# Hybrid decoder trunk on one core: order of the projection blocks, of the convolution taps and of the weights' low halves

**Profile.** One profiled execution on the slowest core, in us unless ns is written; L12 is line 12 of the kernel. 1 busy time (PEld: TensorE's weight loads), 2 busy tenths in 40 slices (PEclk: granted clock), 3 DMA queues, 4 the chain that ended last, 5 costly groups with the idle time before them and its releaser, 6 DMA issues.

```text
span 1041.7 us, 33608 instructions
## 1 busy us (share of the span) xinstructions
PE 889.8 (85%) x10073; PEld 656.3 (63%) x10074; DVE 730.7 (70%) x1057; ACT 486.3 (47%) x929; POOL 353.7 (34%) x368
## 2 busy tenths in 40 slices
PE   4999999999559999379999998999879996898910
PEld 3999999999138888346666665656445663555500
DVE  5389888988882332777878886878558783575848
ACT  6511111000452222247777776767547673565723
POOL 1422222200340000035666664646335551444510
PEclk8999999999779998589999999999889998989865
DMA  7811110000154332965949999999999999999976
GB/s 252 305 41 41 60 40 0 9 12 2 59 204 155 113 110 97 385 240 212 384 154 367 408 408 407 407 407 408 407 406 407 407 407 408 406 407 407 406 288 276
DMA packets 85303, 268.69 MB, mean 258 GB/s; under 512 B 12440, under 2 KB 20816, under 8 KB 85280
## 3 DMA queue, kind: packets, MB, share of 16 engines
q1 hardware_dynamic: 77504, 251.47, 62.6%
q0 software_dynamic: 7776, 16.94, 4.5%
HBM read 249.74 MB, written 22.94 MB: 262 GB/s over the span
## 4 chain that ended last, share of the span: by engine, by line
PE 58%; DMA 27%; DVE 8%; issue 3%; ACT 2%; SPq 1%; DVEq 1%; ACTq 0%; POOL 0%; POOLq 0%
DMA raw<-in_w_up 13%; PE ps L1410 12%; PE ps L1237 10%; PE ps L1238 10%; PE ps L1239 10%; DMA raw<-in_w_down 9%; PE ps L1436 6%; DMA raw<-in_w_gate 3%; PE ps L1393 2%; PE ps L1339 2%; DVE mix L906 2%; PE ps L1246 1%; PE ps L1387 1%; PE ps L1413 1%; SPq L431 1%
## 5 line engine op out<-in xcount | busy, mean ns | idle before, releaser
L1410 PE MATMUL ps<-gate_cur,xt 128*32 128x256 f32 x1264 | 320.3, 397 | 25.9 <-DVE up_cur L1167 22.4
L1413 PE MATMUL ps<-raw,xt 128*32 (+1 forms) x1264 | 321.0, 398 | 0.0
L1411 PE MATMUL ps<-up_cur,xt 128*32 128x256 f32 x1264 | 320.3, 398 | 0.0
L1412 PE MATMUL ps<-up_cur,xt 128*32 128x256 f32 x1264 | 320.3, 397 | 0.0
L1167 DVE COPY up_cur<-raw 128x1024 f32 (+1 forms) x240 | 158.7, 709 | 114.0 <-DMA raw<-in_w_up 77.4
L776 ACT COPY gate_cur<-raw 128x512 f32 (+1 forms) x320 | 184.0, 619 | 73.7 <-DMA raw<-in_w_gate 67.4
L1410 PEld LDWEIGHTS ps<-gate_cur,xt 128*32 128x32 f32 x1264 | 133.9, 113 | 133.9 <-DVE up_cur L1167 30.3
L1173 DVE COPY down_cur<-raw 128x1024 f32 (+1 forms) x316 | 200.6, 697 | 4.4 <-PE ps L1436 0.6
L906 DVE SCALAR_TENSOR_TENSOR mix<-a_buf,chan_sb,mix 128x1024 f32 x120 | 167.9, 1399 | 16.9 <-DVE mix L906 0.2
L595 POOL DMA_INDIRECT y_rows<-y_sb,sidx_cur x79 | 94.7, 1199 | 202.1 <-ACT y_sb L801 198.0
L1237 PE MATMUL ps<-xn_hi,wi_hi 128*128 128x346 f32 (+1 forms) x480 | 155.2, 323 | 0.6 <-DVE xn_lo L876 0.6
(11 more groups left out here) (208 smaller groups left out, 1222.0 us busy)
## 6 DMA issues: line engine op xcount, KB each, us to landing
raw<-in_w_gate SPq DMA_DIRECT2D x128, 512.0 KB
raw<-in_w_up SPq DMA_DIRECT2D x128, 512.0 KB
raw<-in_w_down SPq DMA_DIRECT2D x128, 512.0 KB
stage<-in_w_in SPq DMA_DIRECT2D x20, 512.0 KB, 4.3
ys<-y_rows SPq DMA_DIRECT2D x16, 512.0 KB, 9.8
x_in<-in_x SPq DMA_DIRECT2D x8, 512.0 KB, 4.6
stage<-in_w_out SPq DMA_DIRECT2D x8, 512.0 KB, 9.4
x_res<-in_x SPq DMA_DIRECT2D x8, 512.0 KB, 5.0
```

The source lines that it names most:

```text
L1410: mm(ps[32:64, par, 0:HF], x_k, gate_cur[q][:, j, :], start=start, stop=stop)
L1411: mm(ps[64:96, par, 0:HF], x_k, up_cur[q][:, F * j:F * j + HF], start=start, stop=stop)
L1412: mm(ps[96:P, par, 0:HF], x_k, up_cur[q][:, F * j + HF:F * j + F], start=start, stop=stop)
L1413: ins = mm(ps[0:32, par, 0:HF], x_k, gate_of(base, q, j), start=start, stop=stop)
```

**Old kernel.**

| what | before |
|---|---|
| time, median of 3 | 1043.67 us |
| the profiled execution | 1043.46 us, its span 1041.7 us |
| PE busy in the span | 889.8 us (85%) |
| DVE busy | 730.7 us (70%) |
| ACT busy | 486.3 us (47%) |
| POOL busy | 353.7 us (34%) |
| DMA, mean over the span | 258 GB/s |
| granted PE clock, whole run | 0.915 |
| chain that ended last | PE 58%, DMA 27%, DVE 8%, issue 3%, ACT 2% |

**Computes.**

```python
h = jnp.concatenate([meta, x], axis=1)
xn = rms_norm(h, norm_mix_g[l])
proj = xn @ w_in[l]                       # 1024 -> 2560
u, gl, sc_b, sc_c, v = jnp.split(proj, ...)   # 512 columns each
a = u * jax.nn.sigmoid(gl)
a = causal_depthwise_conv(a, conf_dw_w[l]) + conf_dw_b[l]     # 31 taps
a = jax.nn.silu(layer_norm(a, conf_ln_g[l], conf_ln_b[l]))
s = sc_b * causal_depthwise_conv(sc_c * v, sc_conv_w[l])      # 3 taps
h = h + jnp.concatenate([a, s], axis=-1) @ w_out[l]
hn = rms_norm(h, norm_ffn_g[l])
# then: router, the top 2 of 32 experts (SwiGLU), final rms_norm
```

**Patch.** The projection's blocks are put in another order: `GL` and `UU` of all four groups first, then `CC`, `VV`, `BB` group by group, over a ring of five weight slots; each group gets an `a_buf` of its own. The loops over the groups are unrolled, and most taps are issued in pairs, one of one group and one of another. POOL makes only the first five low halves; the 19 after these (15 of `w_in`, 4 of `w_out`, which go through the same ring) are made by DVE between taps, and the last four of `w_out` by DVE beside the layer norm. The output projection of row tiles 0 and 1 is cut in two: the half over the short convolution's channels is issued behind the variances, the half over the normalised channels later. `rstd` is gone (`std` is overwritten). The table load and the order of the rest stay.

```diff
+RING = 5
+ORDER = [(q, j) for j in range(NJ) for q in (GL, UU)] + [(q, j) for j in range(NJ) for q in (CC, VV, BB)]
+AT = {block: n for n, block in enumerate(ORDER)}
+NB = len(ORDER)
+KC = KD // 2
...
-    wo_hi = at("wo_hi", [P, KD, D], F32R, R1)
-    wo_lo = at("wo_lo", [P, KD, D], F32R, R1 + KD * D * 4)
-    r = Bump(R2, R3)
+    r = Bump(ST + 8 * D * 4, ST + NC * D * 4)
+    a_buf += [r(f"a_buf{i}", [P, PAD + TG]) for i in range(1, NJ)]
+    r = Bump(R1, R2)
+    wo_hi = r("wo_hi", [P, KC, D], F32R)
+    wo_lo = r("wo_lo", [P, KC, D], F32R)
...
+        for n in range(RING, NB):
+            low_half(sp.wait_ge, n - RING)
+            load_in(n)
+        for k in (7, 0, 1, 2, 3):
+            low_half(sp.wait_ge, NB - RING + WO_SLOT[k])
+            sp.dma_start(stage[:, WO_SLOT[k], :], w_out[k * P:(k + 1) * P, :]).then_inc(wo_full[k], 16)
...
-        pool.wait_ge(conv_done, NJ)
-        for k in range(KD):
-            pool.wait_ge(wo_h, k + 1)
-            nc.gpsimd.tensor_tensor(wo_lo[:, k, :], stage[:, WO_SLOT[k], :], wo_hi[:, k, :].bitcast(F32),
-                                    ALU.subtract).then_inc(wo_l, 1)
+        def wi_low(n):
+
+            pool.wait_ge(wi_h, n + 1)
+            raw_w = stage[:, n % RING, :] if n < NB else stage[:, WO_SLOT[n - NB + KC], :]
+            nc.gpsimd.tensor_tensor(wi_lo[:, n % RING, :], raw_w, wi_hi[:, n % RING, :].bitcast(F32), ALU.subtract).then_inc(wi_l, 1)
+
+        for n in range(RING):
+            wi_low(n)
...
+        for n, (q, j) in enumerate(ORDER):
+            for b, (t0, w) in enumerate(BLK):
+                act.wait_ge(proj, 3 * n + b + 1)
+                if q == GL:
+                    if j:
+                        act.wait_ge(ev_dve, DVE_TILES.index(tile_of(UU, j - 1, b)) + 1)
+                    nc.scalar.activation(sig[:, t0:t0 + w], bank(3 * n + b)[:, 0:w], ACT.Sigmoid).then_inc(ev_act, 1)
+                elif q == CC:
+                    if j:
+                        act.wait_ge(ev_dve, DVE_TILES.index(tile_of(VV, j - 1, b)) + 1)
+                    nc.scalar.copy(c_sb[:, t0:t0 + w], bank(3 * n + b)[:, 0:w]).then_inc(ev_act, 1)
+            if n + RING < NB + KC:
+                wi_split(n + RING)
...
+        def m_half(t, conv):
+            ks = slice(0, KC) if conv else slice(KC, KD)
+            nc.scalar.copy(m_hi[:, t, ks, :], rows(t)[:, ks, :]).then_inc(mh_done, 1)
...
         load_table(ACT.Sqrt)
+        act.wait_ge(ev_dve, len(DVE_TILES))
+        m_half(0, False)
+        wo_split(0, 2)
         squares(0)
-        wo_split(5, 6)
+        m_half(1, False)
+        wo_split(2, KC)
         squares(1)
         deviation(0)
-        wo_split(6, KD)
         deviation(1)
         ln_silu(0)
-        act.wait_ge(ev_dve, EV_D * (NJ + 1))
-
-
-        m_split(0, 0)
-        m_split(1, 1)
+        m_half(0, True)
+        m_half(1, True)
         for q in (1, 2, 3):
             ln_silu(q)
...
+        def tap(j, k):
+            y, src = mix[:, j, :], a_buf[j][:, k:k + SEQ]
+            if k == 0:
+                ins = v.tensor_scalar(y, src, const(j, 0), const(j, CB), ALU.mult, ALU.add)
+            else:
+                dve.wait_ge(conv_step[j % 2], (TAPS - 1) * (j // 2) + k)
+                ins = v.scalar_tensor_tensor(out=y, in0=src, scalar=const(j, k), in1=y, op0=ALU.mult, op1=ALU.add)
+            if k < TAPS - 1:
+                ins.then_inc(conv_step[j % 2], 1)
+            else:
+                ins.then_inc(conv_done, 1)
+
+        def taps(j, lo, hi):
+            for k in range(lo, hi):
+                tap(j, k)
+
+        def two(j, lo, i, lo_i, count):
+            for k in range(count):
+                tap(j, lo + k)
+                tap(i, lo_i + k)
...
+        def w_low(n):
+            dve.wait_ge(wi_h, n + 1)
+            raw_w = stage[:, n % RING, :] if n < NB else stage[:, WO_SLOT[n - NB + KC], :]
+            v.tensor_tensor(wi_lo[:, n % RING, :], raw_w, wi_hi[:, n % RING, :].bitcast(F32), ALU.subtract).then_inc(wi_d, 1)
+
+        def wo_low(k):
+            dve.wait_ge(wo_h, k + 1)
+            v.tensor_tensor(wo_lo[:, k, :], stage[:, WO_SLOT[k], :], wo_hi[:, k, :].bitcast(F32),
+                            ALU.subtract).then_inc(wo_l, 1)
+
+        dve.wait_ge(pads, NJ)
+        gated(0)
+        w_low(5)
+        taps(0, 0, 7)
+        w_low(6)
+        taps(0, 7, 15)
+        gated(1)
+        w_low(7)
+        two(0, 15, 1, 0, 4)
+        w_low(8)
+        two(0, 19, 1, 4, 4)
+        gated(2)
+        w_low(9)
+        two(0, 23, 1, 8, 4)
+        w_low(10)
+        two(0, 27, 1, 12, 4)
+        gated(3)
+        w_low(11)
+        two(1, 16, 2, 0, 4)
+        w_low(12)
+        two(1, 20, 2, 4, 4)
+        short(0)
+        w_low(13)
+        two(1, 24, 2, 8, 3)
+        gate_b(0)
+        w_low(14)
+        two(1, 27, 2, 11, 4)
+        w_low(15)
+        two(2, 15, 3, 0, 3)
+        short(1)
+        w_low(16)
+        two(2, 18, 3, 3, 2)
+        gate_b(1)
+        w_low(17)
+        two(2, 20, 3, 5, 4)
+        w_low(18)
+        two(2, 24, 3, 9, 3)
+        short(2)
+        w_low(19)
+        two(2, 27, 3, 12, 2)
+        w_low(20)
+        gate_b(2)
+        two(2, 29, 3, 14, 2)
+        w_low(21)
+        taps(3, 16, 21)
+        w_low(22)
+        taps(3, 21, 27)
+        short(3)
+        w_low(23)
+        taps(3, 27, TAPS)
+        gate_b(3)
...
+        def m_low_half(t, conv):
+            ks = slice(0, KC) if conv else slice(KC, KD)
+            dve.wait_ge(mh_done, 2 * conv + t + 1)
+            v.tensor_tensor(m_lo[:, t, ks, :], rows(t)[:, ks, :], m_hi[:, t, ks, :].bitcast(F32), ALU.subtract).then_inc(ml_done, 1)
...
+        m_low_half(0, False)
+        wo_low(0)
+        center(0)
+        m_low_half(1, False)
+        center(1)
+        wo_low(1)
+        wo_low(2)
+        normalise(0)
+        wo_low(3)
+        m_low_half(0, True)
+        m_low_half(1, True)
+        normalise(1)
+        normalise(2)
+        normalise(3)
...
+        for n in range(1, NB):
             for b in range(3):
+                project(n, b)
...
+        pe.wait_ge(ev_act, len(ACT_TILES))
+        pe.wait_ge(conv_done, NJ)
+        for h in range(2):
+            for j in range(NJ):
                 ins = mm(ps[:, 4 + h, :], ones_cw[:], mix[:, j, half(h)], start=j == 0, stop=j == NJ - 1)
-                if j == NJ - 1:
-                    ins.then_inc(mean_done, 1)
+            ins.then_inc(mean_done, 1)
+        pe.wait_ge(ev_dve, len(DVE_TILES))
...
+        def out_half(t, par, conv):
+            for b in range(2):
+                for k in range(KC) if conv else range(KC, KD):
+                    w_hi, w_lo = (wo_tile(k, low)[:, 512 * b:512 * b + 512] for low in (False, True))
+                    ins = three(ps[:, 2 * par + b, :], m_hi[:, par, k, :], m_lo[:, par, k, :], w_hi, w_lo, k == KC, k == KC - 1)
+            if conv:
+                ins.then_inc(op_done, 1)
...
+        low_half(pe.wait_ge, NB + KC - 1)
+        for t in range(2):
+            pe.wait_ge(ml_done, t + 1)
+            out_half(t, t, False)
+        pe.wait_ge(wo_l, KC)
         pe.wait_ge(param_in[2], 16)
-        out_proj(0, 0)
-        out_proj(1, 1)
+        for t in range(2):
+            pe.wait_ge(ml_done, t + 3)
+            out_half(t, t, True)
```

More of the change, by code:

```diff
@@ L128, in trunk @@
     r = Bump(R4, ST)
-    a_buf = r("a_buf", [P, PAD + TG])
+    a_buf = [r("a_buf0", [P, PAD + TG])]
     cv = r("cv", [P, TG])
@@ L142, in trunk @@
     x_res = r("x_res", [P, 2, D])
-    std = at("std", [P, 2, 512], F32, r.o)
-    rstd = at("rstd", [P, 2, 512], F32, r.o + 4096)
     hn = r("hn", [P, 2, D])
-    hn_t = r("hn_t", [P, KD, P])
-    g_ffn_b = r("g_ffn_b", [P, D])
+    std = at("std", [P, 2, 512], F32, R2 + (RING - 1) * D * 4)
+    hn_t = at("hn_t", [P, KD, P], F32, R2 + (RING - 1) * D * 4)
+    g_ffn_b = at("g_ffn_b", [P, D], F32, R2 + (2 * RING - 1) * D * 4)
     r = Bump(R4, R5)
@@ L276, in trunk @@
     consts = sem("consts")
+    pads = sem("pads")
+    conv_step = [sem(f"conv_step{i}") for i in range(2)]
+    wi_d = sem("wi_d")
     rconsts = sem("rconsts")
@@ L348, in trunk, with tile_of, bank, low_half @@
     o_out = [sem(f"o_out{i}") for i in range(2)]
-    EV_A, EV_D = 6, 9
-    WO_SLOT = [5, 6, 7, 8, 9, 10, 11, 0]
+    WO_SLOT = [1, 2, 3, 4, 5, 6, 7, 0]
+    ACT_TILES = [3 * n + b for n, (q, j) in enumerate(ORDER) if q in (GL, CC) for b in range(3)]
+    DVE_TILES = [3 * n + b for n, (q, j) in enumerate(ORDER) if q in (UU, VV, BB) for b in range(3)]
     A0C, BC, FC = 0, 9, 17
-    def bank(q, b):
-        return ps[:, (3 * q + b) % 8, :]
+    def tile_of(q, j, b):
+        return 3 * AT[q, j] + b
+    def bank(i):
+        return ps[:, i % 8, :]
+    def low_half(wait, n):
+        if n < RING:
+            wait(wi_l, n + 1)
+        else:
+            wait(wi_d, n - RING + 1)
+    def wo_tile(k, low):
+        if k >= KC:
+            return (wi_lo if low else wi_hi)[:, k - KC, :]
```

(167 more changed lines are left out.)

12 lines of the change are left out of this document (3 added, 9 removed).

**After the run.** Faster: a run takes 2.6% less time than it did.

| | before | after |
|---|---|---|
| time, median | 1043.53 us (4 runs, 1040.93 to 1043.95) | 1016.35 us (4 runs, 1013.77 to 1017.64) |
| span of the profiled execution | 1041.7 us | 1014.1 us |
| last tap ends | 278.3 us | 259.4 us |
| from the last tap to the end of the router's last matmuls | 142.2 us | 131.9 us |
| from there to the end | 621.2 us | 622.8 us |

The ratio is 0.9738, with a 95% interval of 0.9723 to 0.9754: 27 us less, where 11 were forecast. The last three rows split the span. Nineteen microseconds are gone ahead of the last tap, ten between it and the end of the router, and 1.6 are given back in the dispatch and the experts.

A forecast was written before the change was run, and what follows sets the result against it. VectorE was taken as the bound up to the last tap at 278 us; 3 (convolutions) + 2 (layer norm) + 6 (early output halves), about 11 us less, gave 1033 us, range 1027 to 1041.

The forecast's parts named there:

- both places: Up to the last tap, 3 us gained; behind it, in layer norm and output projection, the larger part, 2 + 6 us.
- the part ahead of the last tap: VectorE's convolutions end 2 to 4 us earlier, about 275 us; counted as 3 us in the sum.
- 13 us of contention: VectorE's taps: GpSimd's work beside them seems to cost 0.11 us on each, 13 us in all.
- 13 us of gaps saved: VectorE's taps: three quarters, now in pairs, lose their 0.14 us gap to the dependent neighbour, 13 us less.
- 23 us of low halves: 19 low halves move onto VectorE at 1.22 us per subtraction, so 23 us come back.
- 2 us net for the layer norm: Without GpSimd's subtractions beside four small multiplications 7 us leave the chain; three low halves and two half splits return 5.
- 6 to 8 us for the early half of the output products: Half of row tiles 0 and 1 is multiplied while TensorE used to wait 12.08 us; 6 to 8 us gained.
- The shift through the experts: Behind the output projection, dispatch and expert weight stream should shift with its end, about 11 us earlier, to 1033 us.
- The way to slower: Paired taps keep gaps, low halves cost neighbours over 1.22 us, late evictions hold up TensorE: about 1049 us; slower 0.09.

**Why the prediction was wrong.**

The kernel became 27 us faster, and 11 were forecast. The direction and both places were right; the part ahead of the last tap, forecast at about 3 us and taken for the smaller, was 19.

**The main cause.** The last tap of the 31-tap convolutions ends at 259.4 us instead of 278.3: 19 us of the 27. Two things make this together. The gate and value blocks come first, so that the last 4 taps stand behind a step of the short convolution whose last tile is projected some 11 us before the end, where 13 taps, 18.4 us, stood behind the very last projected tile (259.4 us); and VectorE's taps became cheap enough to be done by the time TensorE ends its projection at 260 us. Neither is enough. The old order with its loop written out had the taps at 1.32 us each and still ended them at 277.4 us (1040.8 us in all), since VectorE waited for the last tiles and then had 17.1 us of taps to do. The new order with single chains of taps and with GpSimd making the low halves ended them at 271.5 us (1030.9 us). With the new order one way of making the taps cheap is enough: pairs of taps alone, or the low halves on VectorE alone, both ended them at 260.5 us (1016.3 and 1018.4 us).

**The step that failed.** The prediction said that the convolutions would end 2 to 4 us earlier, about 275 us, by 13 us of contention and 13 us of gaps saved against 23 us of low halves; they ended 18.9 us earlier. It took VectorE's own work for the only bound up to the last tap and put the new order of the blocks at nothing. But VectorE had caught up with TensorE at the last tile, so in the old order cheaper taps could shorten little but the 18.4 us behind that tile: written-out code moved the last tap by 0.9 us. And VectorE's work itself was mis-sized. Tap and gap together went from 184.8 to 148.4 us, 36 us less instead of 26: the paired taps were priced at their length of 1.29 us without a gap and follow each other by 1.20 us, overlapping by 0.08 us, and the single ones were left at 1.43 us and fell to 1.31, because the loop form had made most of their gap. The low halves cost 1.15 us each, not 1.22: 22 us instead of 23. The remaining 5 us or so, left over when 4 us of new waits for TensorE are paid, were not counted at all: the reads of PSUM and the short convolution lost gaps too, and the last gate now stands behind the last tap. Taken apart into single chains, each tap waiting for the one in front of it, the taps and the gaps before them took 8.0 us more. The Trainium skill, "VectorE: DVE Perf Modes", section "The DRAIN you can't avoid", has that eight copies took the same 13.88 us with a semaphore after each and with one after the last only. Here every tap signals and waits in both arrangements, and what changed is whether its wait is already met when its turn comes: 1.31 us from start to start where it is for the tap just in front, 1.20 us where it is for the tap before that. So a semaphore that must be waited for did cost 0.11 us on these taps.

**Contention with GpSimd was named rightly, but with paired taps its removal was worth nothing.** With the 19 low halves given back to GpSimd the time was 1016.3 us, the same: they made VectorE's instructions 26.5 us longer in place of 22 us of work. Only with single chains as well did the time grow, by 14.5 us, since then VectorE had no slack left. The prediction's 0.11 us per tap, 13 us over fourteen of GpSimd's subtractions, also held only for the kernel before and for the taps alone: with the other instructions beside them each subtraction cost 1.1 us there, and 1.5 to 1.9 us where the taps had no gaps. Four multiplications with both inputs in SBUF took 8.28 us beside GpSimd and 1.43 us alone, while the subtractions of the mean, with one input in PSUM, took 0.62 us each with GpSimd and without. The Trainium skill, "SBUF — State Buffer", section "Who interferes with whom", states that a VectorE instruction with two SBUF inputs contends with a GpSimd instruction that reads SBUF, and that one with at most one SBUF input outside the two-port modes does not; for these two the traces agree.

**Behind the last tap the sum was about right.** 2 us net for the layer norm and 6 to 8 us for the early half of the output products were forecast. From the last tap to the end of the router 10.3 us went. With the early halves taken back 6.1 us of them returned (7.8 us in the medians; some 2 us are nine matmuls at the lower clock, 0.43 us apart instead of 0.23, after 6.15 us of waiting); the other 4.2 us are what is left for the layer norm. Most of them are probably the four multiplications that waited for GpSimd (6.7 us less), against the low halves that VectorE makes there; leaving only those last four to GpSimd changed nothing (1016.0 us), so the likely difference is that eight no longer run there together. That was not tried by itself.

**The shift through the experts held.** From the end of the router to the end of the span it was 621.2 us before and 622.8 us after. The end followed the router and not the start of the expert weights' stream: with only the last four low halves of w_out on GpSimd the first expert weight was asked for at 272.2 us instead of 278.3 us, and the time stayed the same.

**The way to slower did not come:** TensorE waited for no tile up to the last tap, paired taps kept no gap, and a low half cost 1.15 us.

**What to carry to other kernels.**

When two engines end a stage together, ask two questions apart: what stands in program order behind the last input, and how long the engine's own work is. Against the first a faster engine gains little: written-out code alone moved the last tap by 1 us here. Against the second an order gains only a part: with the new order as well the last tap came 7 us sooner, with cheap taps on top 19 us. And savings beyond the slack of the other engine are worth nothing, so the terms of a sum must be cut off where the other engine's end is. Price a dependent instruction by its start-to-start step as the loop has it, and expect written-out code and independent neighbours to lie below the instruction's own length.

**What was not expected of the hardware.**

- The same 31-tap instruction of 1.28 to 1.29 us follows its neighbour by 1.43 us in a loop with register-valued addresses and waits, by 1.31 us in written-out code, and by 1.20 us when the neighbour is independent and its wait already met. Addresses and waits were changed together, so which of the two costs the 0.11 us is open.
- A subtraction of GpSimd on 128x1024 costs VectorE 1.1 us when VectorE's taps have gaps, and 1.5 to 1.9 us when they have none. The first tap of a chain and the first step of the short convolution, with one tensor input in SBUF, suffer too: with the loop written out they took 1.93 and 2.04 us in the mean instead of 0.81 and 0.75. So does GpSimd: its 18 subtractions beside paired taps took 4.25 us in the mean, beside single chains 2.8 us, and ahead of the taps 2.4 us, as its records have them.
- Doing those subtractions on VectorE itself, 1.15 us each, is about as dear as having them done beside taps with gaps, and cheaper than beside taps without.
